# A product with a block of zeros behind each pair of blocks in the first five retrieval stages

**Profiler page.** How to read it: one execution, slowest core, us unless ns; L and a number is a source line. 1 busy time by engine, 2 the same in 40 slices (tenths; PEclk the granted TensorE clock), 3 DMA queues, 4 the chain that set the end, 5 groups by cost and what they waited for, 6 DMA issues and landing times.

```text
span 1766.4 us, 21127 instructions
## 1 busy us (share of the span) xinstructions
PE 1459.3 (83%) x7808; PEld 880.3 (50%) x7808; DVE 896.1 (51%) x2104; ACT 562.2 (32%) x1402; POOL 292.4 (17%) x277
## 2 busy tenths in 40 slices
PE   5999857677877767767555999999989999999997
PEld 4586733344543223333111799887854545534343
DVE  5787565576676666666664797522231122111112
ACT  3013454444544343444343237401121111111111
POOL 0100022234433343443442000000000000000000
PEclk8998978899999787788778999999999999999999
DMA  9761177799999999999998434363479999999994
GB/s 396 265 262 60 37 274 274 257 416 408 404 366 426 413 421 417 426 427 419 427 427 340 153 124 157 106 238 131 168 282 427 427 427 428 427 428 427 427 427 184
DMA packets 80001, 571.89 MB, mean 324 GB/s; under 512 B 9136, under 2 KB 9392, under 8 KB 11184
## 3 DMA queue, kind: packets, MB, share of 16 engines
q0 software_dynamic: 39312, 286.28, 39.8%
q1 hardware_dynamic: 40608, 284.55, 39.6%
HBM read 569.75 MB, written 1.05 MB: 323 GB/s over the span
## 4 chain that ended last, share of the span: by engine, by line
PE 53%; DMA 25%; DVE 11%; ACT 6%; issue 3%; POOL 1%; SPq 0%; DVEq 0%; POOLq 0%; ACTq 0%
DMA big<-in_peer_dram,misc 14%; PE bank L1689 12%; DMA big<-in_moe_down_dram 10%; PE bank L1496 8%; PE bank L1335 7%; DVE big L2000 4%; PE bank L1132 4%; PE bank L1280 2%; PE bank L1136 2%; PE bank L1677 2%; PE bank L1564 2%; PE bank L1357 1%; DMA ring<-in_first_dram 1%; POOL big L618 1%; PE bank L1479 1%
## 5 line engine op out<-in xcount | busy, mean ns | idle before, releaser
L1335 PE MATMUL bank<-big 128*64 128x512 f32 x1024 | 325.4, 769 | 213.2 <-ACT big L794 213.2
L618 POOL DMA_INDIRECT big<-in_peer_dram,misc x256 | 283.0, 1105 | 551.0 <-PE bank L1335 395.9
L1335 PEld LDWEIGHTS bank<-big 128*64 128x64 f32 x1024 | 74.6, 162 | 400.1 <-ACT big L794 285.5
L2000 DVE SCALAR_TENSOR_TENSOR big<-big 128x1024 f32<-128x1024 f32 x128 | 155.7, 1225 | 107.4 <-DMA big<-in_peer_dram,misc 106.5
L2000 DVE SCALAR_TENSOR_TENSOR big<-big,misc 128x1024 f32<-128x1024 f32 x128 | 154.7, 1223 | 78.1 <-DMA big<-in_peer_dram,misc 77.6
L788 ACT ACTIVATE misc<-misc 128x1 f32<-128x1 f32 x256 | 51.4, 201 | 310.7 <-DVE big L2000 305.5
L1689 PE MATMUL bank<-big 128*64 128x512 f32 x640 | 140.3, 592 | 1.3 <-ACT big L1017 1.3
L1689 PE MATMUL bank<-big,misc 128*64 128x512 f32 x512 | 114.9, 596 | 19.6 <-DMA big<-in_moe_down_dram 13.5
L1496 PE MATMUL bank<-H,ring 128*128 128x256 f32 x448 | 101.2, 388 | 5.9 <-DVE H L2097 3.0
L1496 PEld LDWEIGHTS bank<-H,ring 128*128 128x128 f32 x448 | 87.1, 195 | 19.5 <-issue 7.2
L1689 PEld LDWEIGHTS bank<-big 128*64 128x64 f32 x640 | 50.7, 137 | 87.4 <-issue 85.7
(11 more groups left out here) (409 smaller groups left out, 2266.3 us busy)
## 6 DMA issues: line engine op xcount, KB each, us to landing
big<-in_moe_down_dram SPq DMA_DIRECT2D x64, 1024.0 KB, 20.1
ring<-in_second_dram SPq DMA_DIRECT2D x36, 1024.0 KB
ring<-in_first_dram SPq DMA_DIRECT2D x33, 1024.0 KB
big<-in_moe_gate_dram SPq DMA_DIRECT2D x32, 1024.0 KB, 20.5
big<-in_moe_up_dram SPq DMA_DIRECT2D x32, 1024.0 KB, 19.4
ring<-in_moe_gate_dram SPq DMA_DIRECT2D x32, 1024.0 KB, 22.4
misc<-in_mod_rest_dram POOLq DMA_DIRECT2D x16, 1024.0 KB, 5.5
big<-in_moe_far_up_dram SPq DMA_DIRECT2D x16, 1024.0 KB, 24.0
```

Of the source, the lines that this page charges most:

```text
L618: pool.indirect_dma_start(out=gathered[b % GATHERS], out_offset=None, in_=t["peer"], in_offset=bass.IndirectOffsetOnAxis(ap=rows[:, b % 32 ...
L1335: last = nc.tensor.matmul(bank[2 * tt + half][HALF * g:HALF * (g + 1), :], diag[:, b % DIAGS, :], gathered[b % GATHERS][:, a:a + 512], sta ...
L2000: dve.scalar_tensor_tensor(u, u, 1.0, x_pairs[b // (BLOCKS // 2)][:, b % 2, :], ALU.mult, ALU.mult, accum_out=dots[:, b % 32:b % 32 + 1]). ...
```

**Starting point.**

- time, median of 3 runs: 1766.72 us (1765.87 to 1767.38)
- span of the profiled execution: 1766.4 us
- TensorE (PE) busy: 1459.3 us, 83%
- VectorE (DVE) busy: 896.1 us, 51%
- ScalarE (ACT) busy: 562.2 us, 32%
- HBM traffic: 323 GB/s over the span
- pairs added (L1335), first and last start: 240.9 and 968.8 us
- L1335 matmuls, minimum, median, maximum: 592, 643, 1117 ns

**Reference program.**

```python
def one(xc):
    ...
    s = jnp.einsum('chpd,hpnd->chpn', q, subkeys, preferred_element_type=jnp.float32)
    sv, si = lax.top_k(s, PEER_TOPK)
    ...
    best, pos = lax.top_k(cand.reshape(C, PEER_HEADS, PEER_TOPK * PEER_TOPK), PEER_TOPK)
    ...
    g = jax.nn.softmax(best, axis=-1)
    ue = jnp.take(u, ids, axis=0)
    ve = jnp.take(v, ids, axis=0)
    a = jax.nn.gelu(jnp.einsum('cd,chkd->chk', xc, ue), approximate=False)
    return jnp.einsum('chk,chkd->cd', (g * a).astype(xc.dtype), ve)
```

**Patch.** A block of 128 x 128 in `big`, `nothing`, is set to zero by VectorE before the retrieval. Behind each pair p from 1 to 39, TensorE multiplies it with 512 columns of x and adds the product, which is zero, into the bank that the pair was added to. The work before the pair and behind it stays as it is.

```diff
@@ -271,6 +271,7 @@
         pair_ident = small[:, 140:140 + HALF]
+        nothing = area(10112, P)
@@ -1336,6 +1337,11 @@
                 last.then_inc(S("block_done"), 2)
 
+            def add_nothing(p):
+                if p == 1:
+                    pe.wait_ge(S("nothing_ready"), 1)
+                nc.tensor.matmul(bank[p % 2][:], nothing, x_pairs[0][:, 0, 0:512], start=False, stop=False)
+
             def sum_mem():
@@ -1428,6 +1434,8 @@
                     kv(kvs)
                     kvs += 1
                 add_pair(p)
+                if 0 < p < 5 * HALF_PAIRS:
+                    add_nothing(p)
                 if p in QUERY_AT:
                     key_scores(QUERY_AT[p])
@@ -2036,6 +2044,7 @@
             dve.tensor_tensor(pair_ident, ident[:, 0:HALF], ident[:, HALF:P], ALU.add).then_inc(S("pair_ident_ready"), 1)
+            dve.memset(nothing, 0.0).then_inc(S("nothing_ready"), 1)
             top_keys(0, 0)
```

**Forecast.** Two limits were taken to alternate: a chain of waits with TensorE's clock low from 240 to about 350 us, gathers from 360 us. +6.4, -4.5 and +1 us made +2.9 us, about 1769.5 us, range 1760 to 1777 us.

**Effect.** Slower: a run takes 0.74% more time than it did.

| | before | after |
|---|---|---|
| time, median of 6 runs each | 1766.91 us (1763.71 to 1771.7) | 1778.43 us (1776.28 to 1785.01) |
| span of the profiled execution | 1766.4 us | 1777.3 us |

The ratio is 1.0074, with a 95% interval of 1.0058 to 1.0090: slower by 13.1 us (10.2 to 15.9). The ratio is not the quotient of the two medians, which lie 11.5 us apart. The profiled execution of after took 1779.09 us.

The account below looks back on a forecast made before the run.

Parts of the forecast that it names:

- The direction: Whole kernel: slower by 0.16%, +2.9 us; chances 0.43 slower by over 0.2%, 0.28 within 0.2%, 0.29 faster by over 0.2%.
- the rule that an added product pays only on the path: First five retrieval stages: a product on the chain of waits is paid; where gathers fill DMA time it costs nothing.
- The price of a warm product: Each added product of 512 columns: about 0.91 us at the full clock, 1.8 us at half.
- The early stretch: From 240 to about 350 us: about seven products on the chain cost +6.4 us, and an earlier warm clock returns -4.5 us.
- the 2.7 us that I had forecast for a link: Early chain: a cold link, pair plus score step, carries (3.68 - 1.94) + (2.01 - 1.06) = 2.7 us over a warm one.
- a give-back of about the size that I put in: Early chain, five cold links: a third of 13.5 us comes back through the earlier warm clock, -4.5 us.
- The term for the stretch behind 350 us: Gather-bound stretch from 360 us: products free until they hold back gathers; +1 us where TensorE does, around 480 to 520 us.
- the reading of one window: From 360 us on: gathers take all of the DMA time, with TensorE full or nearly so at a clock of 1.00.
- My strongest way to the other side: From 240 to 350 us: clock stays up, nearly all 13.5 us return against 7.4 us cost, ending near 1760.5 us; faster: chance 0.29.
- The 13.5 us themselves: Early chain from 240 to 350 us: five cold links at 2.7 us each, the time a warm clock could save.

**Why the prediction was right about the direction and wrong about the size.**

**Main cause.** The added products are TensorE's own time, 1.05 us each in the chain of waits, and they are paid where TensorE works without a gap. With nine of the 39 behind pairs 8 to 16 alone, where the last of the attention is followed by the output projection, the kernel was 7.4 us slower; with the other 23 behind pairs 17 to 39 alone 5.5 us; with seven behind pairs 1 to 7 alone 1.8 us (interval -0.7 to +4.2). The whole change cost 13.1 us. 39 products of the same size placed where TensorE waits for the gathers, behind pairs 64 to 102, cost 0.7 us (-1.2 to +2.5). With a quarter of the columns the loss fell to 3.7 us. The traces show the price directly: where TensorE works without a gap, the delay against before grows by 0.8 to 0.9 us for each product.

**The direction, and the rule that an added product pays only on the path, were right.** The direction was no confident forecast: its chance stood at 0.43. The price of a warm product was also right: I took 0.91 us from a sum of eight smaller ones, the chain shows 1.05 us with about 0.2 us given back by the work behind it, and the nine products cost 0.82 us each.

**The early stretch cost about 5 us and not 1.9 us.** I forecast seven products on the chain of waits up to 350 us at 0.91 us each, 6.4 us, and 4.5 us back because the products would bring the full clock sooner. Seven is what the chain of after shows between 236 and 350 us, but they take 9.0 us: five of them 1.05 or 1.06 us, and two behind slow pairs 1.75 and 2.01 us. I had priced all at the full clock. From the end of pair 2 to the end of pair 12 the delay grew by 5.2 us, from -3.3 to +1.9, so about 4 us of the 9.0 were given back or hidden. (I count from pair 2, for two traces with no product before it were ahead there as well, by 3.0 and 0.9 us.) The granted clock between 240 and 350 us rose from 0.77 to 0.84, and at pair 5 the gain can be read off: the pair took 2.57 us in place of 3.68 and the query behind it 2.05 in place of 2.93, together 2.0 us, against 2.07 us for the product between them. There the earlier rise paid for its product and no more. At pair 2 the gain was larger: 1.94 us in place of 3.68 and 1.06 us in place of 2.01 for the score step behind it, the 2.7 us that I had forecast for a link, though two of the five traces with no product before it had 2.59 and 2.51 us for the pair as well. So a give-back of about the size that I put in exists, but it covers less than half of what the products cost on the chain, and with products behind pairs 1 to 7 alone the kernel did not become faster (+1.8 us, -0.7 to +4.2). Pairs 3, 8 and 9 of after stayed cold behind their gaps, at 3.68, 3.59 and 3.68 us. Of the Trainium skill, "TensorE: Matmul & The Clock Gate", Part 1, says that the clock has the two levels 1.2 and 2.4 GHz and that activity brings the higher one. The trace agrees in that a pair takes either 3.68 or 1.94 us or something between, and in that pair 5 was shorter in all three traces with products before it (2.57, 2.71 and, with 128 columns, 3.30 us) than in the five without (3.68 us).

**The term for the stretch behind 350 us was mis-sized most.** I wrote that an added product costs nothing there until it holds back the gathers, and put +1 us for the places where it does. Measured with the products behind pairs 17 to 39 alone, all of which lie behind 370 us, it is 5.5 us, and the products behind pairs 12 to 16, with about half of the 7.4 us, come behind 349 us as well: about 9 us in place of 1. The failed step is the reading of one window: between 360 and 370 us before, the DMA share was 1.01 and TensorE busy for 10.00 of 10.00 us. I read the first number as the limit. The chain of waits of before for that time goes through pairs (1.87 us), queries (1.98 us) and projections (3.57 us) with no wait for a gather until 368.95 us; the prediction went by the chain only up to 350 us. A gather can keep the DMA engines busy and still not be waited for. From 400 to 525 us, in turn, the slack is short: the chain of before has 29 us of waits for gathers, that of after 16 us. The 13.8 us of products on that chain added 4.6 us to the delay, most of it in runs of pairs between two such waits (pairs 27 to 32: 6.6 to 10.9 us).

**The sum.** Forecast were 6.4 us on the early chain, less 4.5 us, and 1 us later, together +2.9 us. By the three parts it was 1.8 us behind pairs 1 to 7, 7.4 us at pairs 8 to 16 and 5.5 us behind them. Divided at 350 us, with half of the 7.4 us on each side, that is an estimate of 5.5 us early and 9 us later, against 13.1 us for the whole. My strongest way to the other side, a warm clock over the whole early stretch and 13.5 us back, did not happen: the clock rose to 0.84 and the kernel became 13.1 us slower. The 13.5 us themselves were counted too high: of the five slow pairs on the chain of before only those at 240.89 and 261.12 us are followed by a score step of 2.01 us, the first of them has no product ahead of it, and the one at 323.95 us took 2.65 us and not 3.68.

**What stays open.** With two products behind each of the pairs 8 to 16 the delay at pair 16 doubled (14.0 against 6.9 us), but the time was only 11.7 us over before (8.3 to 15.0). How the gather-bound stages make up for part of a delay was not tried. How the 4 us of the early stretch divide into time that the clock gave back and time hidden in waits was not separated either.

**What to carry to other kernels.**

Before filler work is put on an engine to keep its clock up, look at the chain of waits for the whole stretch in which it will stand: in places where the engine has no gap it costs its full length, and where it has long gaps the faster clock shortens only the work right behind, which here did not pay for the filler in any group of places that was tried. A full DMA share in a window does not say that transfers are the limit there; where an engine is busy for all of the same window, as here, the chain of waits has to decide. If filler is wanted, try it in parts, by place, since here nine of 39 products made more than half of the cost and 39 others none that could be measured.

**What the runs showed that I had not expected.**

**When the clock rises varies by itself, and it moves the work by about 2 us.** Of the traces of kernels without any product before pair 8, two had pair 8 at +0.4 and -0.4 us against before, and two at -3.1 and -0.9 us. The two last had gained 2.1 us between pair 0 and pair 2 of the same program: the score step behind pair 0 took 1.06 us in them against 2.01 us in the other two, and pair 2 took 2.59 and 2.51 us against 3.68. Another case in which the clock is seen: at pair 12 the clock rose later with products behind pairs 1 to 7 alone than before. The windows of before, then of that kernel:

```profile
350.00:355.00 5.00, 5.00 (x40) 3.81 (x38) 1.79 (x5) 0.57 (x3) 1.15 (x2) 1.00 0.81 274
```

```profile
350.00:355.00 5.00, 5.00 (x30) 4.95 (x30) 0.35 (x1) 1.08 (x5) 1.53 (x2) 0.50 0.71 256
```

The chain of each has the first of the output projections there, before and then with the seven products, all of which lie well before it:

```profile
349.75 3.77 PE bank L1260 x32
```

```profile
350.63 5.87 PE bank L1261 x32
```

That is 2.1 us for one step of the same work. The same section of the Trainium skill says that the moment of the rise depends on the phase of a monitor that runs freely of the kernel's start. These traces agree with that in effect, but no run here shows the monitor. It means that an effect of 2 us on the early stages can't be read from one trace against one other, but only where traces that share the code up to there agree, as the four do between pairs 2 and 8.

**A clock of 0.96 instead of 0.79 was worth nothing where gathers were waited for**: 39 late products raised it by 0.12 to 0.17 in four of five windows from 660 to 860 us, and the time stayed within -1.2 to +2.5 us of before.
